# Output projection of a decoder layer: turning the gated rows with VectorE blocks and SBUF-to-SBUF transfers instead of TensorE transposes

**Profile.** How to read it: one execution, slowest core, us unless ns; L and a number is a source line. 1 busy time by engine, 2 the same in 40 slices (tenths; PEclk the granted TensorE clock), 3 DMA queues, 4 the chain that set the end, 5 groups by cost and what they waited for, 6 DMA issues and landing times. The chain is left out here.

```text
span 1930.4 us, 47135 instructions
## 1 busy us (share of the span) xinstructions
PE 1877.6 (97%) x18076; PEld 1458.2 (76%) x18076; DVE 1052.5 (55%) x3034; ACT 886.1 (46%) x2042; POOL 430.4 (22%) x569
## 2 busy tenths in 40 slices
PE   7999999999999999999999899999999999999998
PEld 6989898876787767776677566666666788888886
DVE  4433332687854567667767555555556742323232
ACT  5322232588842355566565544444444543333332
POOL 0111111345203130134101322223222421111110
PEclk9999999999999999999999999999999999999999
DMA  8533333644456620112101698776775643333331
GB/s 299 156 108 110 115 108 111 177 157 124 133 160 177 197 61 18 48 38 69 26 18 28 213 304 275 212 230 229 228 233 178 238 154 98 98 106 115 106 107 47
DMA packets 192238, 270.80 MB, mean 140 GB/s; under 512 B 37176, under 2 KB 152328, under 8 KB 183128
## 3 DMA queue, kind: packets, MB, share of 16 engines
q1 hardware_dynamic: 172344, 170.27, 30.6%
q0 software_dynamic: 19712, 98.01, 14.7%
HBM read 212.99 MB, written 54.95 MB: 139 GB/s over the span
## 5 line engine op out<-in xcount | busy, mean ns | idle before, releaser
L102 PE MATMUL proj_acc<-proj_w_hi,proj_x_hi 128*128 128x512 f32 (+2 forms) x512 | 184.0, 359 | 10.2 <-DVE proj_x_lo L372 8.9
L103 PE MATMUL proj_acc<-proj_w_lo,proj_x_hi 128*128 128x512 f32 (+2 forms) x512 | 182.2, 356 | 0.0
L104 PE MATMUL proj_acc<-proj_w_hi,proj_x_lo 128*128 128x512 f32 (+2 forms) x512 | 182.2, 356 | 0.0
L1873 DVE CUSTOM_DVE_ANT_0 mla_probs<-mla_scores,keep_in_rms 128x512 f32<-128x512 f32 x192 | 124.8, 688 | 59.1 <-PE mla_scores L1747 59.0
L1823 ACT ACTIVATE mla_probs<-mla_probs,mla_bias 128x256 f32<-128x256 f32 (+15 forms) x128 | 153.0, 1197 | 8.2 <-DVE mla_bias L1877 7.0
L1747 PE MATMUL mla_scores<-prompt_kr_parts,mla_q_parts 64*128 64x512 f32 (+3 forms) x640 | 134.1, 366 | 0.0
L2232 PE MATMUL dec_scores<-dec_keysT,sample_q_lat 128*64 128x256 f32 x1024 | 123.1, 383 | 1.1 <-ACT dec_probs L2361 1.0
L2347 ACT ACTIVATE dec_pT<-dec_outs 128x256 f32<-128x256 f32 x80 | 30.8, 385 | 189.3 <-PE dec_outs L2254 154.1
L2341 ACT ACTIVATE dec_keysT<-dec_turned 128x512 f32<-128x512 f32 (+1 forms) x160 | 89.6, 561 | 59.5 <-PE dec_turned L2188 57.8
L102 PEld LDWEIGHTS proj_acc<-proj_w_hi,proj_x_hi 128*128 128x128 f32 x512 | 97.6, 191 | 21.0 <-issue 8.8
L104 PEld LDWEIGHTS proj_acc<-proj_w_hi,proj_x_lo 128*128 128x128 f32 x512 | 97.4, 190 | 10.8
(11 more groups left out here) (473 smaller groups left out, 4870.0 us busy)
## 6 DMA issues: line engine op xcount, KB each, us to landing
win_v_tile<-wv_out SPq DMA_DIRECT2D x75, 128.0 KB
memory_x_raw<-in_xT SPq DMA_DIRECT2D x17, 512.0 KB, 5.1
proj_rows<-in_x SPq DMA_DIRECT2D x17, 512.0 KB, 4.1
featT<-proj_featT POOLq DMA_DIRECT2D x34, 256.0 KB, 2.8
late_ckv<-in_xT SPq DMA_DIRECT2D x17, 512.0 KB, 6.7
late_ckv<-in_x SPq DMA_DIRECT2D x17, 512.0 KB, 4.3
y_out<-host_buf POOLq DMA_DIRECT2D x16, 512.0 KB, 6.5
dec_k_rows<-in_win_k SPq DMA_DIRECT2D x64, 96.0 KB, 6.3
```

Of the source, the lines that this page charges most:

```text
L102: pe.matmul(out, lh, rh, start=start, stop=False)
L103: pe.matmul(out, lh, rl, start=False, stop=False)
L104: return pe.matmul(out, ll, rh, start=False, stop=stop)
L1873: dve.tensor_tensor_reduce(probs[:, u % 2, w, c * CH:c * CH + wide], scores[:, n % 3, 0:wide], add, -MLA_SCALE, -LOWEST, ALU.add, ALU.min, ...
```

**Timings so far.**

| | before |
|---|---|
| median of 3 runs | 1935.36 us (1935.2 to 1937.7) |
| span of the profiled execution | 1930.4 us |
| PE busy | 1877.6 us (97%), x18076 |
| DVE busy | 1052.5 us (55%) |
| ACT busy | 886.1 us (46%) |
| hardware_dynamic DMA queue | 172344 packets, 170.27 MB |

**Task.**

```python
def mixer_output(x, o_lat, o_b, o_c, gate, w_uv, w_out):
    B, S, _ = x.shape
    o_a = jnp.einsum('bshc,chd->bshd', o_lat, w_uv).reshape(B, S, MIX_A)
    o = jnp.concatenate([o_a, o_b.reshape(B, S, MIX_B), o_c.reshape(B, S, MIX_C)], axis=-1)
    return x + (o * jax.nn.silu(gate)) @ w_out
...
y_prompt = rmsnorm(xp, norm_final)
y_sample = rmsnorm(xs, norm_final)
```

**Change tried.** VectorE turns `gated` in blocks of 32x32 into a buffer `blocks`, and sixteen transfers from SBUF to SBUF per tile (32 partitions of 1 KB each) put the blocks on the partitions where they belong, in a buffer `mixed`. The high and low parts are now read from `mixed`. The features come out in another order on the partitions, so `w_out` is loaded in that order, by four transfers for each 128 rows instead of one. The transposes of TensorE and their PSUM buffer are gone.

```diff
+        self.blocks, self.mixed = self.raw[4], self.raw[5].rearrange("p (b c j t) -> p b c j t", b=4, c=2, t=UNIT)
...
-    turned = b.ps("turned", [P, 2, 4, P])
+    blocks, mixed = late.blocks, late.mixed
+    split_feature = "(q j f) n -> j q f n"
...
+    def by_block(part, c):
+        return part[:, c, :, :].rearrange("p j (b t) -> p j b t", t=UNIT)
+    def mixed_of(c):
+        return mixed[:, :, c, :, :].rearrange("p b j t -> p j b t")
...
     def load_out(sp, k):
-        sp.dma_start(out_from[k], io["w_out"][k * P:(k + 1) * P, :]).then_inc(out_loaded[k], 16)
+        rows = io["w_out"].rearrange(split_feature, q=4, f=UNIT)[k]
+        for q in range(4):
+            sp.dma_start(out_from[k][UNIT * q:UNIT * q + UNIT, :], rows[q]).then_inc(out_loaded[k], 4 * 4)
...
         def load(n, u):
...
                 load_mix(sp, t)
+            move_blocks(n - 1)
             sp.wait_ge(normed, n + 1)
             sp.dma_start(rows[:, u, :], io["x"][t, :]).then_inc(rows_loaded[u], 16)
+        def move_blocks(n):
+            sp.wait_ge(blocks_turned, n + 2)
+            sp.wait_ge(low_done, n * 2 + 2)
+            for q in range(4):
+                for f in range(4):
+                    sp.dma_start(mixed[UNIT * f:UNIT * f + UNIT, q, :, :, :].rearrange("p c j t -> p (c j t)"),
+                                 blocks[UNIT * q:UNIT * q + UNIT, f * 256:f * 256 + 256]).then_inc(mixed_loaded, 16)
...
         load(NT_PROMPT, 0)
+        move_blocks(LAST)
...
         def split_mixed(n, u):
+            act.wait_ge(mixed_loaded, n * 256)
+            act.wait_ge(y_done, n * 2 - 1)
             for c in range(2):
-                act.wait_ge(turned_done, n * 2 + c)
-                act.wait_ge(y_done, n * 2 - 1)
-                act.activation(m_hi[1 - u][:, c, :, :], turned[:, c, :, :], ACT.Copy).then_inc(high_done, 1)
+                act.activation(by_block(m_hi[1 - u], c), mixed_of(c), ACT.Copy).then_inc(high_done, 1)
...
-                dve.tensor_tensor(m_lo[1 - u][:, c, :, :], turned[:, c, :, :], m_hi[1 - u][:, c, :, :].bitcast(F32), ALU.subtract).then_inc(low_done, 1)
+                dve.tensor_tensor(by_block(m_lo[1 - u], c), mixed_of(c), by_block(m_hi[1 - u], c).bitcast(F32), ALU.subtract).then_inc(low_done, 1)
...
                 dve.tensor_tensor(gated[:], gated[:], mix[:], ALU.mult).then_inc(gated_done, 1)
+                dve.wait_ge(gated_done, n + 2)
+                if back:
+                    dve.wait_ge(mixed_loaded, n * 256)
+                dve.transpose(blocks, gated[:]).then_inc(blocks_turned, 1)
...
-        def turn(n):
-            pe.wait_ge(gated_done, n + 2)
-            for c in range(2):
-                pe.wait_ge(low_done, n * 2 + c + 1)
-                for j in range(4):
-                    mm = pe.transpose(turned[:, c, j, :], gated[:, (4 * c + j) * P:(4 * c + j + 1) * P], ident[:])
-                mm.then_inc(turned_done, 1)
...
-        def tile(n, u, between=None):
+        def tile(n, u):
             gates(n, 0)
-            turn(n - 1)
             gates(n, 1)
-            project(n - 1, u, between)
+            project(n - 1, u)
...
         tile(NT - 2, 0)
-        tile(NT - 1, 1, between=lambda: turn(NT - 1))
+        tile(NT - 1, 1)
         project(NT - 1, 0)
```

More of the change, by code:

```diff
@@ L2614, in output_projection @@
     pats_loaded, pats_scaled, pats_added = (b.sem(n) for n in ("pats_loaded", "pats_scaled", "pats_added"))
-    gate_done, silu_done, gated_done, turned_done, high_done, low_done, y_done = (
-        b.sem(n) for n in ("gate_done", "silu_done", "gated_done", "turned_done", "high_done", "low_done", "y_done"))
+    gate_done, silu_done, gated_done, blocks_turned, mixed_loaded, high_done, low_done, y_done = (
+        b.sem(n) for n in ("gate_done", "silu_done", "gated_done", "blocks_turned", "mixed_loaded", "high_done", "low_done", "y_done"))
     summed, squared, meansq, root, inverted, normed, stored, out_free = (
@@ L2738, in split_out @@
             for j in some:
-                act.wait_ge(out_loaded[j], 16)
+                act.wait_ge(out_loaded[j], 64)
                 if j >= 2:
@@ L2761, in slot @@
                     act.wait_ge(gate_done, n * 2 + c + 2)
-                    act.wait_ge(turned_done, n * 2 + 1)
+                    act.wait_ge(blocks_turned, n + 1)
                     act.activation(gated[:, c * 512:(c + 1) * 512], gate[:, c, :], ACT.Silu, scale=rms[:, u:u + 1]).then_inc(silu_done, 1)
@@ L2786, in vector @@
         dve.sem_inc(gated_done, 1)
+        dve.sem_inc(blocks_turned, 1)
         dve.sem_inc(low_done, 2)
@@ L2849, in tensor @@
     def tensor(pe):
-        pe.sem_inc(gate_done, 1)
-        pe.sem_inc(turned_done, 1)
         pe.sem_inc(y_done, 3)
@@ L2861, in gates, with project @@
             mm.then_inc(gate_done, 1)
-        def turn(n):
-            pe.wait_ge(gated_done, n + 2)
-            for c in range(2):
-                pe.wait_ge(low_done, n * 2 + c + 1)
-                for j in range(4):
-                    mm = pe.transpose(turned[:, c, j, :], gated[:, (4 * c + j) * P:(4 * c + j + 1) * P], ident[:])
-                mm.then_inc(turned_done, 1)
-        def project(n, u, between=None):
+        def project(n, u):
             pe.wait_ge(low_done, n * 2 + 4)
@@ L2874, in project @@
             for c in range(2):
-                if c and between:
-                    between()
                 pe.wait_ge(summed, n * 2 + c + 1)
@@ L2919, in first_gates @@
         else:
+            pe.sem_inc(gate_done, 1)
             pe.wait_ge(late.x_low, 1)
```

**After the run.** Slower: a run takes 0.57% more time than it did.

| | before | after |
|---|---|---|
| median | 1935.65 us (1935.2 to 1937.7, 4 runs) | 1950.11 us (1944.8 to 1952.5, 4 runs) |
| ratio to before | | 1.0057, 95% interval 1.0033 to 1.0082 |
| span of the profiled execution | 1930.4 us | 1946.9 us |

The change makes the kernel slower, by 14.5 us in the medians (6 to 16 us by the interval of the ratio) where about 6 were forecast. The page after: busy time by engine, and two lines of the 40 slices.

The account below looks back on a forecast made before the run. TensorE, never idle for long in the output stage, was taken as the bound, with two uncovered stalls at its start and end: 1935.4 - 14.8 + 15 + 5.7 = 1941 us, range 1933 to 1953.

Parts of the forecast that it names:

- The transposes leave TensorE's path and give back 14.8 us: Output stage: eight transposes per tile, charged with 0.87 us, leave TensorE; 17 tiles give back 14.8 us.
- The new chain, some 16 us, is hidden in the steady loop by 19.6 us of matmuls: Steady loop: mix loads 3, issuing 8, landing 2.1, high and low parts 2.4 us, covered by TensorE's other matmuls.
- The turn on VectorE takes 1.2 us: Each tile's 32x32 turn of 128x1024 on VectorE: below 1.7 us by size, taken as 1.2 us.
- The opening stall is 15 us: Before the first projection: blocks land near 1571.7, it starts near 1574.3 instead of near 1559.5, a new 15 us stall.
- The closing stall is 5.7 us: Before the last projection: its input is ready at 1916.6 while TensorE is ready at 1910.9, so 5.7 us.
- The clock might fall in the idle stretches: TensorE's clock might fall in the idle stretches, which would add to the time; no size given.
- The strongest way to the other side: Issues cost 0.33 not 0.51 us, first blocks move earlier; each stall shrinks about 3 us, time 1935; faster 0.12.

**Why the prediction was right in its cause and short in its size.**

The main cause: the turned rows now reach TensorE through a chain that only the loop covers. TensorE stands idle for 20.2 us before the first projection and for 6.4 us before the last one, and runs at half clock behind both (3.5 us); the transposes taken off it give back only 15.1 us. With the first tile's transfers issued ahead of the loop, and nothing else altered, the first stall fell to 7.0 us and the kernel was level with the one before (ratio 1.0007, interval 0.9989 to 1.0024).

Point by point:

- *The transposes leave TensorE's path and give back 14.8 us.* Right. A tile went from 22.65 to 21.76 us, 0.89 us each, 15.1 us for 17 tiles.
- *The new chain, some 16 us, is hidden in the steady loop by 19.6 us of matmuls.* Right, with less to spare. TensorE was busy for 300.00 of the 300 us between 1600 and 1900 us of the trace, before and after, and no wait is listed there. But the chain took 16.5 to 17.9 us in these tiles, and the low parts were ready only 1.6 to 3.0 us before the projection. The sum of stalls, clock and transposes, done for the change and five variants of it, left at most 0.1 us over.
- *The turn on VectorE takes 1.2 us.* Right: 1.245 us.
- *The opening stall is 15 us.* Right in kind, short by 5.2 us, and here the sum failed. Four terms were mis-sized or left out; the times after are counted from VectorE's copy of the last sample rows, which comes 1.97 us later in the trace after than before. (a) The loads of the output weights in pieces of 32 partitions were counted as hidden. The first transfer was issued 2.3 us later than 1561.5, where the forecast has it, and with the weights loaded as before (a run for its timing alone, since the features then meet other rows of them) the stall fell from 20.2 to 17.9 us. (b) A transfer from SBUF to SBUF takes SyncE 0.59 us to issue, 0.63 us from start to start, not the 0.51 read from the weight loads. From the first issue to the last landing it took 11.6 us where the forecast has 10.2, although the landing was 0.2 us shorter than taken. (c) ScalarE loads a function table (1.28 us) between the landing of the blocks and the first high part, which the sum left out; from the landing to the first projection it took 3.5 us where the forecast has 2.6, although the splitting was shorter than taken. (d) The transposes of the first tile were counted twice: among the 17 given back, and in 1559.5, from which the stall was counted and at which they were done. Without them TensorE was ready 0.9 us sooner and stood still that much longer. The four add up to 5.4 us before rounding (20.2 against 14.8, which the forecast rounds to 15).
- *The closing stall is 5.7 us.* Nearly right: 6.4 us. Issuing took 10.0 us, not 8, part of which the shorter landing and splitting gave back. With a second engine issuing half of the transfers this stall fell to 1.7 us.
- *The clock might fall in the idle stretches.* Named, but put into the sum with nothing. It fell to 1.2 GHz both times and cost 2.0 and 1.5 us.
- *The strongest way to the other side: issues at 0.33 us and the first blocks moved earlier, about 3 us off each stall.* The issues went the other way, to 0.59 us, and the change doesn't move the first blocks earlier. A run that does took 13.2 us off the opening stall.

Together: the sum forecast 15 + 5.7 - 14.8 = 5.9 us, the stage measured 14.5. The difference of 8.6 us is 5.2 from the opening, 0.7 from the end and 3.5 from the clock, less 0.8 more that was given back (0.3 by the transposes, 0.5 by a wait of the kernel before that is gone).

Why the weights came late: windows taken while they load show the DMA engines busy all the time in both kernels, and yet moving at very different rates. Before, 1532 to 1540 us:

```profile
1532.00:1540.00 8.00, 6.73 (x34) 5.28 (x33) 7.11 (x17) 5.75 (x8) 4.92 (x5) 1.00 1.03 398
```

After, 1543 to 1549 us (the last two columns are DMA share and GB/s):

```profile
1543.00:1549.00 6.00, 6.00 (x51) 5.17 (x50) 5.10 (x6) 3.37 (x5) 0.60 (x1) 1.00 1.03 232
```

The change with the weights loaded as before, 1548 to 1556 us:

```profile
1548.00:1556.00 8.00, 7.32 (x57) 6.02 (x56) 7.01 (x11) 5.72 (x6) 3.67 (x5) 1.00 1.02 409
```

398 and 409 GB/s with 128 partitions in a transfer of weights, 232 GB/s with 32, at a full share in all three. The Trainium skill, "SBUF — State Buffer", section "Door 1: The DMA port swizzle", says that a transfer over partitions 0 to 31 reaches half of SBUF's sixteen DMA ports, with about 218 GB/s as its limit. The measured 232 GB/s is near that figure but 6% above it, and these transfers went to all four quarters of the partitions in turn. No run separates the ports from the size of a transfer (128 KB in place of 512), so the cause of the lower rate is not shown.

The rivals: that the weights are the main cost of the opening fell, since loading them as before took only 2.3 us off the stall. That the transfers' own time or their landing makes the stalls fell, since SyncE and ScalarE issuing eight each of the same transfers shortened both by about 5 us (20.2 to 15.1, 6.4 to 1.7), with the last landing unchanged at 1.9 us. That the loop loses something fell with the sums.

Not shown: whether any form of the change beats the kernel before. With the first tile's transfers early and two engines issuing in every tile, the output stage was 1.1 us shorter in the trace than before the change, but the ratio of the times, 0.9993, has an interval of 0.9974 to 1.0012.

**What to carry to other kernels.**

Work taken off the busiest engine pays once per tile, but the latency that replaces it is paid in full wherever the pipeline isn't filled: at the first and the last tile. Walk through the queue that issues the new transfers at these two tiles, see what stands in front of them, and count the issue of each transfer from a row of its own kind. Where work taken off an engine is counted as given back, let the wait behind it begin that much earlier too. To an idle stretch of TensorE like the two here add the half-clock matmuls behind it, 1.4 to 2.9 us in these runs behind stalls of 6.4 us and more. And look at what the loop has to spare: 1.6 us here in every second tile, so by estimate a chain only 2 us longer would have cost time there too.

**What the hardware showed that was not expected.**

- An SBUF-to-SBUF transfer of 32 partitions of 1 KB lands in 1.8 us but takes 0.59 us to issue, more than the 0.42 us of a 128 KB load of weights over 32 partitions from HBM. While SyncE issued mix loads beside it, one such transfer took 3.73 us to land.
- A wait of TensorE of 2.2 us, with matmuls right up to it, was followed by half clock for 3.5 us; one of 1.0 us, and one of 1.7 us, were not.
- A load of 512 KB whose source was given in four pieces ran at about 101 GB/s, against 398 GB/s for 128 consecutive rows, and each of the last four such issues took SyncE 4.8 to 5.6 us.
